# Other width classes, and a narrower two-half product, in the expert stage of a hybrid mixer and mixture-of-experts kernel

### What does this kernel compute?

```python
def _clamped_swiglu(hgu):
    x_glu = jnp.minimum(hgu[..., ::2], SWIGLU_LIMIT)
    x_lin = jnp.clip(hgu[..., 1::2], -SWIGLU_LIMIT, SWIGLU_LIMIT)
    return x_glu * jax.nn.sigmoid(SWIGLU_ALPHA * x_glu) * (x_lin + 1.0)

def _moe_sequence(h, w_router, b_router, w_gate_up, b_gate_up, w_down, b_down):
    ...
    xs = h[tok]
    hgu = lax.ragged_dot(xs, w_gate_up, group_sizes) + b_gate_up[e_sorted]
    act = _clamped_swiglu(hgu)
    out = lax.ragged_dot(act, w_down, group_sizes) + b_down[e_sorted]
    out = out * gates.reshape(-1)[order][:, None]
    return jax.ops.segment_sum(out, tok, num_segments=L)
```

### What was edited?

WIDTHS becomes 192, 256, 384, 448, 512, TAKEN becomes 192, 256, 384, 512, and BOTH goes from 256 to 192. So a group of 193 to 256 rows now runs at width 256 with three matmuls for each piece of weight instead of two; one of 257 to 384 rows runs at width 384 on all engines; one of 385 to 448 rows runs at 448 on TensorE and at 512 on the other two. The condition under which TensorE asks whether a block of rows is there is rewritten for the new widths: only the loop of width 192 asks.

```diff
-WIDTHS = (192, 224, 256, 352, 432, 512)
-TAKEN = (192, 256, 432, 512)
-BOTH = 256
+WIDTHS = (192, 256, 384, 448, 512)
+TAKEN = (192, 256, 384, 512)
+BOTH = 192
...
     def gate_up(v, blocks):
-        narrower = max((w for w in WIDTHS if w < v), default=0)
         for b in range((v + 127) // 128):
-            with present(pe, blocks, b) if 128 * b > narrower else nullcontext():
+            with present(pe, blocks, b) if v < 256 else nullcontext():
                 take(pe, E.hT_full[b])
```

### What does the profiler show before the change?

The page is one execution under the profiler, slowest core; times in us unless marked ns, Lnnn a source line. Parts: engine busy times, 40 slices in busy tenths (PEclk is TensorE's granted clock), DMA queues, the critical chain, the costliest instruction groups (busy, mean ns, idle before and its releaser), DMA issues. The chain is left out here.

```text
span 5712.3 us, 92480 instructions
## 1 busy us (share of the span) xinstructions
PE 5356.1 (94%) x30192; PEld 4774.5 (84%) x30193; DVE 3610.4 (63%) x6799; ACT 2686.0 (47%) x5312; POOL 829.6 (15%) x611
## 2 busy tenths in 40 slices
PE   8999979789799999998978999999999999999993
PEld 7777768678699999997767999999898888888883
DVE  6667757433466667776774745655667745477777
ACT  3444421333455556665333634543546634366664
POOL 1101125323100000000450100100101101010113
PEclk9999999899899999999989999999999999999997
DMA  3333244344511011201423744644556644477666
GB/s 142 115 115 107 86 134 156 113 135 137 165 58 46 29 44 43 93 9 56 152 95 120 243 146 158 204 160 151 196 197 223 236 131 159 140 232 244 241 227 228
DMA packets 260437, 809.25 MB, mean 142 GB/s; under 512 B 22304, under 2 KB 168448, under 8 KB 224512
## 3 DMA queue, kind: packets, MB, share of 16 engines
q1 hardware_dynamic: 230352, 717.05, 36.0%
q0 software_dynamic: 27536, 84.88, 6.7%
q10 hardware_dynamic: 2336, 4.45, 0.2%
HBM read 662.84 MB, written 143.47 MB: 141 GB/s over the span
## 5 line engine op out<-in xcount | busy, mean ns | idle before, releaser
L2720 DVE TENSOR_TENSOR e_wl<-r_raw,e_wh 128x1024 fp32r<-128x1024 f32 x770 | 930.2, 1222 | 478.9 <-DVEq L2348 478.5
L2569 PE MATMUL ps<-e_hT,e_wl 128*128 128x192 f32 (+5 forms) x4096 | 1196.8, 292 | 0.0
L2636 ACT CAST e_wh<-r_raw 128x1024 fp32r (+1 forms) x770 | 790.3, 1042 | 850.3 <-ACTq L2348 848.8
L2562 PE MATMUL ps<-e_hT,e_wh 128*128 128x384 f32 (+2 forms) x2560 | 798.9, 375 | 19.5 <-PEq L2348 18.2
L2569 PEld LDWEIGHTS ps<-e_hT,e_wl 128*128 128x128 f32 x4096 | 776.2, 189 | 10.5
L2564 PE MATMUL ps<-e_hT,e_wh 128*128 128x352 f32 (+2 forms) x1536 | 529.0, 344 | 7.4 <-PEq L2348 7.4
L2562 PEld LDWEIGHTS ps<-e_hT,e_wh 128*128 128x128 f32 x2560 | 480.4, 188 | 64.5 <-issue 24.9
L2568 PE MATMUL ps<-e_hT,e_wh 128*128 128x352 f32 (+2 forms) x1536 | 526.9, 343 | 0.0
L2590 PE MATMUL ps<-e_wh,e_aTh 128*128 128x512 f32 x1248 | 504.6, 404 | 5.0 <-PEq L2348 4.8
L1788 ACT CAST a_PT<-ps 128x512 fp32r<-128x512 f32 x512 | 288.0, 589 | 464.6 <-PE ps L1728 464.6
L1743 PE MATMUL ps<-a_PT,a_V 128*128 128x256 f32 (+1 forms) x3264 | 504.4, 294 | 0.2 <-DVE a_PT L1828 0.2
(11 more groups left out here) (368 smaller groups left out, 9667.3 us busy)
## 6 DMA issues: line engine op xcount, KB each, us to landing
r_raw<-in_wgu SPq DMA_DIRECT2D x130, 2048.0 KB, 7.8
r_raw<-in_wdn SPq DMA_DIRECT2D x64, 2048.0 KB, 7.7
m_raw<-in_w SPq DMA_DIRECT2D x56, 1024.0 KB, 4.8
qTd<-p_qt SPq DMA_DIRECT2D x32, 640.0 KB, 6.6
e_bd<-in_bdn SPq DMA_DIRECT2D x32, 512.0 KB, 3.7
kTd<-p_kt SPq DMA_DIRECT2D x32, 448.0 KB, 3.7
a_Q<-qTd SPq DMA_DIRECT2D x7, 2048.0 KB, 9.9
a_V<-vd SPq DMA_DIRECT2D x24, 512.0 KB, 4.2
```

The source lines that it names most:

```text
L2562: t = pe.matmul(both, wh, E.hT[:, :, k, 0:v], start=(k == 0), stop=False)
L2569: t = pe.matmul(p[:, 0:v], wl, E.hT[:, 0, k, 0:v], start=False, stop=(k == 7))
L2636: act.copy(E.wh[:, h, x], raw[:, 2048 * h + 1024 * i:2048 * h + 1024 * i + 1024]).then_inc(E.hi_full, 1)
L2720: return dve.tensor_tensor(lo, src, hi.bitcast(F32), ALU.subtract)
```

### How long did it take before?

| what | value |
|---|---|
| median of 3 executions | 5713.45 us (5711.28 to 5715.12) |
| the profiled execution's own time | 5713.45 us |
| its span | 5712.3 us |
| TensorE matmuls busy | 5356.1 us (94%) |
| TensorE weight loads busy | 4774.5 us (84%) |
| VectorE busy | 3610.4 us (63%) |
| ScalarE busy | 2686.0 us (47%) |
| mean granted TensorE clock | 0.973 of full speed |

### What did the forecast say?

TensorE was taken to bound the expert stage; wider columns and third matmuls (37, 11, 31, 10, less 7.7 us) summed to about +81 us, less 4 us for removed ScalarE and VectorE work: 5790 us, range 5763 to 5815 us.

### Did it help?

Change in run time: +1.1%.

| what | before | after |
|---|---|---|
| median | 5713.06 us (5711.28 to 5715.12) | 5773.95 us (5766.15 to 5780.46) |
| ratio | | 1.0109, 95% interval 1.0098 to 1.0121 |
| span of the profiled execution | 5712.3 us | 5780.7 us |

The kernel became slower by 60.9 us, or 1.1%. The first part of the page after shows the busy time, share of the span and number of instructions of each engine.

A forecast was written before the change was run, and what follows sets the result against it.

The forecast's parts named there:

- What bounds the stage: Expert stage: TensorE sets the pace and the other engines wait for it, so columns and matmuls add up to about +81 us.
- The idle time that the prediction named: TensorE's gate and up matmuls in the expert stage: hardly any idle time, 15 us over sixteen groups in all.
- 352 to 384, and 432: Gate and up: six groups from 352 to 384, 31 us; four of 432 to 448, 10 us; one to 384, 7.7 us less.
- The third matmul: the term that was mis-sized: Gate and up: five groups from 224 to 256 with a third matmul, 37 us; five staying at 256 with one, 11 us.
- the addition: Gate and up: each matmul costs 0.017 to 0.020 us on top of its columns at 1/2.4 ns each.
- The drain: Ten groups lose the second-half copy and addition on ScalarE and VectorE, off the path: 4 us taken off.
- a rival: Ten two-half groups: a shorter drain saves 1 us per bank pair, 80 us come back, time stays 5713 us; same 0.04.

### Why was the prediction right in direction and too high in size?

The prediction was 5790 us, slower by 77 us; the kernel took 5773.95 us, slower by 60.9 us.

**What bounds the stage.** The prediction said that TensorE sets the pace in the expert stage, so that columns and matmuls add up. The bound held. With 73 us less work on ScalarE and 27 us less on VectorE the kernel got slower, and the gate and up loops of TensorE alone grew by 63.8 us in the trace. The idle time that the prediction named, 15 us over sixteen groups, was miscounted: its rows hold 21 groups, and 7.4 of the 15 us are one wait ahead of the first group of the stage.

**The main cause.** The slowdown comes mostly from columns: the wider classes make TensorE stream rows that aren't there. With the new width classes alone, and two matmuls for each weight piece up to 256 columns as before, the kernel was already slower by 48 us (ratio 1.0087, 1.0070 to 1.0104) of the changed kernel's 60.9 us (1.0109, 1.0098 to 1.0121). The third matmul alone, at the old widths, cost 17 us (1.0031, 1.0020 to 1.0043). In the trace of the changed kernel six groups of 257 to 352 rows cost 28.4 us more (62.11 to 66.84 us each), and five of 193 to 224 rows 26.3 us more (41.25 to 46.50 us each). Without the third matmul these five came to 45.46 us, so 4.2 of their 5.25 us come with the columns alone. In the other order the shares differ: with the third matmul at 224 columns they came to 43.67 us, which leaves 2.8 us for the columns, since three matmuls of 224 columns don't get cheaper in step with their columns.

**352 to 384, and 432.** These terms held: 31 us were forecast for the six groups and 28.4 us measured, 10 us for the four groups from 432 to 448 and 10.6 us measured, 7.7 us less for the one that fits 384 and 8.6 us less measured.

**The third matmul: the term that was mis-sized.** The prediction put 0.017 to 0.020 us on top of the columns for each matmul, and so 37 us for the five groups that go from 224 to 256 columns with a third matmul, and 11 us for the five groups of 256 that get one. Measured were 26.3 and 5.0 us, 17 us less together, about the whole miss. A third matmul has no single price. Alone, at the old widths, it cost 0.8 us a group at 256 columns (45.65 to 46.43 us) where the prediction had 2.2 us, and 2.4 us at 224 (41.25 to 43.67 us); at 192 it cost 4.6 us (38.99 to 43.63 us).

Both figures of the prediction for the addition misled. The 0.017 us came from one piece of the three-matmul loop at 352 columns, read as 0.49 us; the mean over all pieces is 0.483 us, which leaves 0.014 us for each matmul. Loops of three wider matmuls agree: 0.361 us for a piece at 256 columns and 0.680 us at 512 make 0.415 ns a column and about 0.014 us on top of each matmul. The 0.020 us came from a loop of two matmuls, 448 and 224 columns wide, and a narrow matmul doesn't follow that line: with three of 224 columns, and with three of 192, the starts are 0.113 us apart in both cases, while columns at 2.4 GHz would take 0.093 and 0.080 us. This least distance is why a third matmul is dear at 192 and 224 columns.

How it acts in the loop of two is only argued. In sum it fits: the piece of 448 and 224 columns took 0.320 us, and a matmul of 448 columns in a loop of three (0.204 us) with one least distance makes 0.317 us. But inside the pair the next start came 0.106 us after the narrow matmul, less than 0.113 us, and 0.214 us after the wide one. At 256 columns, too, the addition of 0.014 us alone would make a third matmul cost 1.8 us a group; the pair of 512 and 256 columns took 0.355 us, 0.008 us more than the two would in loops of three, and that it is dearer leaves only 0.8 us. Why it is dearer stays open.

The page "TensorE: Matmul & The Clock Gate" of the Trainium skill, in its section "LDWEIGHTS (loading the stationary operand)", gives a weight load as about its columns over 1.2, in ns, which is 107 ns for 128 columns. The least distance of 113 ns lies near it, and every gate and up matmul here has a load of 128 columns; but no run here changed the load, so that it is the load that sets the distance is not shown. The same page of the Trainium skill, in "Back-to-back issue gap", puts 2.5 ns on top of N/2.4 for an isolated matmul at the full clock. The matmuls here each come with a weight load and aren't that case: the slope agrees with 0.415 ns a column, and the measured addition is 14 ns.

**The drain.** The prediction took 4 us off for the work of ScalarE and VectorE that goes away in ten groups. The idle time ahead of their gate and up matmuls did fall from 7.4 to 3.8 us. But with the new width classes alone, where these groups still add two halves, it was 3.6 us, so the lost work is not shown to be the reason, and the agreement may be luck. The prediction also named a rival: each of these groups drains 8 pairs of PSUM banks, and if 1 us for each pair hid in the modelled ends of matmuls, 80 us would come back. It fell: with the third matmul and the shorter drain at the old widths, the ten groups got slower by 0.8 and 2.4 us each.

### What carries over to other kernels?

Where TensorE is the bound, a width class is priced by its columns times the pieces of weight: 32 columns too many in three matmuls for each of 128 pieces cost 4.7 us a group here. A matmul more at the same columns cost 0.8 us a group at 256 columns, where starts lay 0.120 us apart, and 2.4 to 4.6 us at 224 and 192, where they came no closer than 0.113 us in the mean. So take the distance of starts from the narrowest loop and from a wide one, over many pieces, before splitting it into columns and a fixed part. Don't fit both from a loop that mixes a narrow matmul with a wide one, or from a single piece.

### What did the runs show of the hardware that was not expected?

In loops of three equal matmuls that each load a new 128-column weight piece, the starts lie 0.113 us apart in the mean, at 192 as at 224 columns; at 256 columns it is 0.120 us. It is no limit for each single start: in the loop of two, the next start came 0.106 us after the matmul of 224 columns.

A longer program can cost more than its instructions. With three matmuls at every width and six versions of the loop, the kernel took 5899 us, 161 us more than with two matmuls kept at 192; only 46 us of it lay in the groups at 192. TensorE waited 94.4 us ahead of the gate and up matmuls, against 26.8 us, and the instruction queue moved 240 packets instead of 136. Each of the 11 waits longer than 2 us between 3300 and 5200 us had instruction packets in it, and after the longest, of 12.0 us, the granted clock was 0.50 (1.2 GHz) for 4 us. With five versions of the loop and three matmuls at every width the queue moved 136 packets again, and the kernel took 5828 us, 45 us above the changed kernel by the ratios. So the extra waits went with the longer program and the packets; for which engine a packet was is not recorded, so that TensorE waited for its own instructions is likely but not shown by itself.
